# Two sweeps over each weight unit: high weights first, low weights after, in a decoder trunk of split fp32r products

**Profiler page.** The page is one execution under the profiler, slowest core; times in us unless marked ns, Lnnn a source line. Parts: engine busy times, 40 slices in busy tenths (PEclk is TensorE's granted clock), DMA queues, the critical chain, the costliest instruction groups (busy, mean ns, idle before and its releaser), DMA issues.

```text
span 1474.1 us, 20756 instructions
## 1 busy us (share of the span) xinstructions
PE 1444.2 (98%) x7688; PEld 1221.5 (83%) x7688; DVE 1267.1 (86%) x1546; ACT 921.1 (62%) x941; POOL 8.2 (1%) x28
## 2 busy tenths in 40 slices
PE   8999989999999999998999999999999999999998
PEld 7977778999989977776888888888888888888887
DVE  7999997866547878986889999999999999999997
ACT  6654535444345646445777777777777777777774
POOL 0000000000000000000000000000000000000000
PEclk9999999999999999999999999999999999999999
DMA  7553344565555433553999999999999999999993
GB/s 264 167 171 115 127 159 158 179 207 181 189 171 158 158 117 113 172 200 143 339 377 361 350 365 352 366 363 347 363 356 357 362 340 366 361 374 365 360 366 131
DMA packets 106308, 385.82 MB, mean 262 GB/s; under 512 B 6272, under 2 KB 48512, under 8 KB 72448
## 3 DMA queue, kind: packets, MB, share of 16 engines
q1 hardware_dynamic: 106240, 384.92, 72.8%
HBM read 383.84 MB, written 1.05 MB: 261 GB/s over the span
## 4 chain that ended last, share of the span: by engine, by line
PE 78%; DVE 7%; issue 1%; ACT 1%; DVEq 0%; POOLq 0%; POOL 0%; ACTq 0%
PE bank L1690 24%; PE bank L1692 24%; PE bank L1691 24%; DVE low L1157 1%; PE bank L2280 1%; PE bank L2227 1%; PE bank L2259 1%; PE bank L1769 1%; PE bank L1828 1%; PE bank L1950 1%; DVE bu L1134 1%; DVE low L1161 1%; ACT high L561 0%; PE bank L1709 0%; DVE tmp L1112 0%
## 5 line engine op out<-in xcount | busy, mean ns | idle before, releaser
L553 ACT ACTIVATE high<-raw 128x2048 fp32r<-128x2048 f32 x99 | 189.8, 1917 | 271.1 <-PE bank L1692 258.9
L1161 DVE TENSOR_TENSOR low<-raw,high 128x2048 fp32r<-128x2048 f32 x132 | 302.2, 2292 | 33.6 <-ACT high L561 33.2
L1161 DVE TENSOR_TENSOR low<-raw_odd,high 128x2048 fp32r<-128x2048 f32 x131 | 299.7, 2292 | 33.9 <-ACT high L561 33.5
L1690 PE MATMUL bank<-high,hT_hi 128*128 128x512 f32 (+1 forms) x848 | 317.8, 375 | 4.3 <-DVE low L1157 4.1
L1692 PE MATMUL bank<-low,hT_hi 128*128 128x512 f32 (+1 forms) x848 | 310.8, 367 | 0.0
L1691 PE MATMUL bank<-high,hT_lo 128*128 128x512 f32 (+1 forms) x848 | 310.7, 366 | 0.0
L1157 DVE TENSOR_TENSOR low<-raw,high 128x2048 fp32r<-128x2048 f32 x99 | 226.1, 2287 | 70.6 <-ACT high L553 70.4
L561 ACT ACTIVATE high<-raw 128x2048 fp32r<-128x2048 f32 x132 | 252.3, 1914 | 33.5 <-PE bank L1692 33.5
L561 ACT ACTIVATE high<-raw_odd 128x2048 fp32r<-128x2048 f32 x131 | 250.3, 1915 | 26.1 <-PE bank L1692 26.1
L1690 PE MATMUL bank<-high,ys_hi 128*128 128x512 f32 x504 | 198.5, 394 | 0.4 <-DVE low L1161 0.4
L1691 PE MATMUL bank<-high,ys_lo 128*128 128x512 f32 x504 | 196.9, 391 | 0.0
(11 more groups left out here) (304 smaller groups left out, 1828.0 us busy)
## 6 DMA issues: line engine op xcount, KB each, us to landing
raw<-moe_w_dram SPq DMA_DIRECT2D x132, 1024.0 KB, 5.0
raw_odd<-moe_w_dram SPq DMA_DIRECT2D x132, 1024.0 KB, 5.0
raw<-w_in_dram SPq DMA_DIRECT2D x50, 1024.0 KB, 5.1
raw<-ffn_w_dram SPq DMA_DIRECT2D x33, 1024.0 KB, 5.1
raw<-w_branch_dram SPq DMA_DIRECT2D x8, 1024.0 KB, 5.0
raw<-w_out_dram SPq DMA_DIRECT2D x8, 1024.0 KB, 4.9
X<-x_dram SPq DMA_DIRECT2D x2, 512.0 KB, 4.1
out_dram<-X SPq DMA_DIRECT2D x4, 256.0 KB, 3.0
```

What stands on the lines that cost most here:

```text
L553: act.activation(high[:, s, :], raw[:, s, :], ACT.Copy).then_inc(hi_ready[s], 1)
L1161: tt(low[:, kind, :], (raw, raw_odd)[odd][:, kind, :], high[:, kind, :].bitcast(F32), ALU.subtract).then_inc(moe_lo[kind], 1)
L1690: pe.matmul(dst, w[0], m[0], start=start, stop=False, skip_group_check=True)
```

**Old kernel.**

| what | value |
|---|---|
| time, median of 3 (range) | 1476.18 us (1476.09 to 1478.52) |
| profiled execution: time, span | 1475.93 us, 1474.1 us |
| TensorE busy, matmuls | 1444.2 us (98%), 7688 |
| TensorE weight loads | 7688, 83% |
| VectorE busy | 1267.1 us (86%) |
| ScalarE busy | 921.1 us (62%) |
| DMA | 385.82 MB, mean 262 GB/s |
| mean granted TensorE clock | 0.995 of full |

**Reference program.**

```python
D_MODEL, SEQ, DEPTH, D_FF, N_EXPERTS, TOP_K = 1024, 256, 2, 2816, 8, 2

def reference(x, ...):
    for i in range(DEPTH):
        h = rms_norm(x, g_mix[i])
        proj = h @ w_in[i]                      # 256-wide branches, attention inputs, 4 x 1024 gate logits
        ...                                     # S5, forgetting attention, convolution, stick-breaking attention
        gates = jax.nn.sigmoid(gate_logit.reshape(bsz, seq, N_BRANCH, D_MODEL))
        merged = jnp.sum(gates * jnp.einsum("blnc,ncd->blnd", ys, w_branch[i]), axis=2)
        x = x + merged @ w_out[i]
        h = rms_norm(x, g_ffn[i])
        if i % 2 == 0:
            ffn = (silu(h @ w1) * (h @ w3)) @ w2
        else:                                   # the same for 8 experts, each row to its top 2
            ffn = moe_ffn(h, router_w[j], router_b[j], moe_w1[j], moe_w3[j], moe_w2[j])
        x = x + ffn
```

**Change tried.** The order of the products in a unit. Before, the three matmuls of a tile followed each other. Now TensorE waits for `high`, runs high weights with the high and the low rows over all tiles, then waits for `low` and runs low weights with the high rows over all tiles. This holds for channel_rows, token_rows, wide_rows (per half of 512 columns where a unit has two), the dense and the expert down products, and the experts' hidden products. The first and last units of a stage (first_channel_rows, first_wide_rows, last_wide_rows, down_end) keep their order. `used`, `moe_used` and the events of a row block hang on the last low product as before on the last product.

```diff
@@ -1702,6 +1702,15 @@
                 pe.wait_ge(lo_ready[s], u.earlier(j) + 1)
                 return s
 
+            def arrive_high(u, j):
+
+                s = u.slot(j)
+                pe.wait_ge(hi_ready[s], u.earlier(j) + 1)
+                return s
+
+            def term(dst, w, m, start=False):
+                return pe.matmul(dst, w, m, start=start, stop=False, skip_group_check=True)
+
             hT = (hT_hi, hT_lo)
             everything = slice(None)
 
@@ -1750,12 +1759,18 @@
             def channel_rows(u, j, dst):
 
 
-                s = arrive(u, j)
-                w = parts(s, KT)
+                s = arrive_high(u, j)
+                w_hi, w_lo = parts(s, KT)
                 for c in range(2):
+                    to, cols = dst[:, c * SEQ:(c + 1) * SEQ], slice(c * P, (c + 1) * P)
                     for k in range(KT):
-                        ins = product(dst[:, c * SEQ:(c + 1) * SEQ], cut(w, everything, k, slice(c * P, (c + 1) * P)),
-                                      cut(hT, everything, k, everything), k == 0, k == KT - 1)
+                        term(to, w_hi[:, k, cols], hT_hi[:, k, :], c + k == 0)
+                        term(to, w_hi[:, k, cols], hT_lo[:, k, :])
+                arrive(u, j)
+                for c in range(2):
+                    to, cols = dst[:, c * SEQ:(c + 1) * SEQ], slice(c * P, (c + 1) * P)
+                    for k in range(KT):
+                        ins = term(to, w_lo[:, k, cols], hT_hi[:, k, :])
                 return ins, s
 
             def first_channel_rows(u, j, dst, t, split_late):
@@ -1790,27 +1805,40 @@
 
             def token_rows(u, j, dst):
 
-                s = arrive(u, j)
-                w = parts(s, KT)
+                s = arrive_high(u, j)
+                w_hi, w_lo = parts(s, KT)
                 for b in range(NB):
+                    to, rows = dst[:, b * DB:(b + 1) * DB], slice(b * P, (b + 1) * P)
                     for k in range(KT):
-                        ins = product(dst[:, b * DB:(b + 1) * DB], cut(hT, everything, k, slice(b * P, (b + 1) * P)),
-                                      cut(w, everything, k, everything), k == 0, k == KT - 1)
+                        term(to, hT_hi[:, k, rows], w_hi[:, k, :], b + k == 0)
+                        term(to, hT_lo[:, k, rows], w_hi[:, k, :])
+                arrive(u, j)
+                for b in range(NB):
+                    to, rows = dst[:, b * DB:(b + 1) * DB], slice(b * P, (b + 1) * P)
+                    for k in range(KT):
+                        ins = term(to, hT_hi[:, k, rows], w_lo[:, k, :])
                 return ins, s
 
             def wide_rows(u, j, nk, k0, last_k, lhs, dst, events=None, free=None):
 
-                s = arrive(u, j)
+                s = arrive_high(u, j)
                 n = UNIT // nk // 512
-                w = parts(s, nk)
+                w_hi, w_lo = parts(s, nk)
                 for half in range(n):
+                    cols = slice(half * 512, (half + 1) * 512)
                     for b in range(NB):
                         if free:
                             free(half, b)
+                        rows = slice(b * P, (b + 1) * P)
                         for k in range(nk):
-                            ins = product(dst(half, b), cut(lhs, everything, k0 + k, slice(b * P, (b + 1) * P)),
-                                          cut(w, everything, k, slice(half * 512, (half + 1) * 512)),
-                                          k0 + k == 0, k0 + k == last_k)
+                            term(dst(half, b), lhs[0][:, k0 + k, rows], w_hi[:, k, cols], k0 + k == 0)
+                            term(dst(half, b), lhs[1][:, k0 + k, rows], w_hi[:, k, cols])
+                    if half == 0:
+                        arrive(u, j)
+                    for b in range(NB):
+                        rows = slice(b * P, (b + 1) * P)
+                        for k in range(nk):
+                            ins = term(dst(half, b), lhs[0][:, k0 + k, rows], w_lo[:, k, cols])
                         last = half == n - 1 and b == NB - 1
                         if events and not last:
                             ins.then_inc(events, 1)
@@ -2166,20 +2194,22 @@
                     def down(u, j, c, odd, first, last):
 
                         pe.wait_ge(g_lo, c + 1)
-                        s = arrive(u, j)
-                        w = parts(s, 2)
                         g = (ys_hi[:, odd, :, :], ys_lo[:, odd, :, :])
                         if last:
                             ins, s = last_wide_rows(u, j, 0, g, 4)
                             ins.then_inc(used[s], 1)
                             return
-                        for half in range(2):
-                            for b in range(NB):
-                                for f in range(2):
-                                    ins = product(bank[4 + 2 * half + b][:, :],
-                                                  cut(g, everything, f, slice(b * P, (b + 1) * P)),
-                                                  cut(w, everything, f, slice(half * 512, (half + 1) * 512)),
-                                                  first and f == 0, last and f == 1)
+                        s = arrive_high(u, j)
+                        w_hi, w_lo = parts(s, 2)
+                        places = [(half, b, f) for half in range(2) for b in range(NB) for f in range(2)]
+                        for half, b, f in places:
+                            to, cols = bank[4 + 2 * half + b][:, :], slice(half * 512, (half + 1) * 512)
+                            term(to, g[0][:, f, b * P:(b + 1) * P], w_hi[:, f, cols], first and f == 0)
+                            term(to, g[1][:, f, b * P:(b + 1) * P], w_hi[:, f, cols])
+                        arrive(u, j)
+                        for half, b, f in places:
+                            to, cols = bank[4 + 2 * half + b][:, :], slice(half * 512, (half + 1) * 512)
+                            ins = term(to, g[0][:, f, b * P:(b + 1) * P], w_lo[:, f, cols])
                         ins.then_inc(used[s], 1)
 
                     u = Units(DENSE0)
@@ -2266,12 +2296,16 @@
 
                 if rows is not None:
                     pe.wait_ge(side_done, rows)
-                pe.wait_ge(moe_lo[kind], g + 1)
-                w = parts(kind, KT // 2)
+                pe.wait_ge(moe_hi[kind], g + 1)
+                w_hi, w_lo = parts(kind, KT // 2)
+                rows = slice(p * P, (p + 1) * P)
                 for j in range(KT // 2):
                     k = kind * KT // 2 + j
-                    ins = product(bank[odd][:, :], cut(slots, everything, k, slice(p * P, (p + 1) * P)),
-                                  cut(w, everything, j, everything), k == 0, k == KT - 1)
+                    term(bank[odd][:, :], slots[0][:, k, rows], w_hi[:, j, :], k == 0)
+                    term(bank[odd][:, :], slots[1][:, k, rows], w_hi[:, j, :])
+                pe.wait_ge(moe_lo[kind], g + 1)
+                for j in range(KT // 2):
+                    ins = term(bank[odd][:, :], slots[0][:, kind * KT // 2 + j, rows], w_lo[:, j, :])
                 ins.then_inc(moe_used[kind], 1)
 
             def turn_hidden(g, odd):
@@ -2283,14 +2317,16 @@
             def down(g, odd, first, last):
 
                 pe.wait_ge(moe_g_lo, g + 1)
+                pe.wait_ge(moe_hi[2], g + 1)
+                w_hi, w_lo = parts(2, 2)
+                places = [(f, slice(f * P, (f + 1) * P), half, slice(half * 512, (half + 1) * 512))
+                          for f in range(2) for half in range(2)]
+                for f, rows, half, cols in places:
+                    term(bank[4 + half][:, :], ys_hi[:, odd, 0, rows], w_hi[:, f, cols], first and f == 0)
+                    term(bank[4 + half][:, :], ys_lo[:, odd, 0, rows], w_hi[:, f, cols])
                 pe.wait_ge(moe_lo[2], g + 1)
-                w = parts(2, 2)
-                h = (ys_hi[:, odd, 0, :], ys_lo[:, odd, 0, :])
-                for f in range(2):
-                    for half in range(2):
-                        ins = product(bank[4 + half][:, :], cut(h, everything, slice(f * P, (f + 1) * P)),
-                                      cut(w, everything, f, slice(half * 512, (half + 1) * 512)),
-                                      first and f == 0, last and f == 1)
+                for f, rows, half, cols in places:
+                    ins = term(bank[4 + half][:, :], ys_hi[:, odd, 0, rows], w_lo[:, f, cols])
                 ins.then_inc(moe_used[2], 1)
 
             def down_end(n, g, odd):
```

**Estimate beforehand.** The prediction took TensorE to bound the kernel nearly everywhere the change acts. About 1 us gained, with about as much given back by later row-block events and the clock, made 1475.8 us, range 1471.0 to 1480.5.

**Effect.** The kernel needs nearly the same time, 0.22% more.

| what | before | after |
|---|---|---|
| time, median of 16 runs each (range) | 1476.54 us (1475.41 to 1479.81) | 1480.27 us (1478.00 to 1482.63) |
| ratio after / before, 95% interval | | 1.0022, [1.0015, 1.0030] |
| profiled execution: time, span | 1475.93, 1474.1 us | 1478.65, 1476.9 us |
| TensorE busy, matmuls | 1444.2 us, 7688 | 1445.3 us, 7688 |

What follows compares the result with a forecast made beforehand.

Steps and rivals of the forecast that it cites:

- the 3.2 us wait for the low weights: Mixer, at 197.90: the high sweep covers this wait, but TensorE then waits for VectorE, leaving about 0.4 us gained.
- 0.9 us in a branch unit: First row block of a branch unit: its events come 0.9 us later, giving back part of the gain.
- 0.4 us at the first units: First units: starting on the high weights gains 0.4 us.
- 0.4 at the end of the first mixer: End of the first mixer: about 0.4 us of gain should be left once TensorE waits for VectorE.
- 0.4 in the second layer: Second layer: some 0.4 us gained, part of a summed gain of about 1 us.
- next to nothing for the clock: New idle time of TensorE may cost clock; with the later row-block events it gives back about 1 us.
- the slower case that it named: Extra wait in some 350 units at 15 ns each, or three or four 1.4 us clock drops: 1481 us; chance 0.22.
- TensorE bounds this stage: Expert stage: TensorE is busy 260.00 of 260.00 us at full clock; only 0.4 us of low-half idle can go.

**Why the prediction was wrong, and where it was right.**

**What the change costs, and where.** The kernel became slower by 0.22% (3.3 us; 3.7 us by the medians), and the traces show why, at the end of the mixers. The half-clock stretch of TensorE moved to a place where nothing absorbs it (1.55 us, layer 0), and the first row block of the last branch unit is finished four products later (0.87 us in each of the two layers). Up to that point VectorE sets the pace and did not wait for TensorE, so an operand that TensorE delivers late makes the kernel late. With the branch units alone back in tile order the kernel was 2.2 us faster than the changed one, with the idle wait of TensorE filled by matmuls 2.8 us faster, with both 5.1 us faster, 1475.21 us: no longer to be told from the 1476.5 us of before (ratio 0.9993, interval 0.9985 to 1.0002).

**First loss: idle time was moved, and the clock with it.** The prediction said that the 3.2 us wait for the low weights would turn into a wait for VectorE. It did: TensorE ran ahead and stood 3.38 us ahead of the gated linear unit, whose operand VectorE wrote at 211.35 us instead of 211.32. Before, the stall came at 197.90 us, so early that TensorE, slow stretch included, still waited another 0.49 us for VectorE at 206.56 us; it cost nothing at the end. A run with the same mixer, in whose trace the clock did not fall there, bears this out: TensorE waited 1.91 us at that later point and VectorE got nothing earlier. Now the slow stretch (granted clock 0.50, the eight products of the gated linear unit in 3.16 us instead of 1.57) lies behind the last point where TensorE waits for VectorE, with the 48 products of a gate and a branch unit still to run. The last branch started at 220.92 us instead of 219.36, 1.56 us later. Eighteen filler matmuls in the idle time kept the clock at 1.00, and the 1.5 us were gone from the trace. The Trainium skill, TensorE: Matmul & The Clock Gate, section "The HAM clock gate (the "warmup" mystery)", gives the same two levels, 1.2 GHz for an idle array and 2.4 GHz for a busy one. The trace agrees, with 0.50 of full clock behind the 3.38 us of idle time.

**Second loss: the first row block is finished later.** The prediction put this at 0.9 us in a branch unit, which the trace bears out: the first block is complete after 10 of 12 products instead of 6, 4 x 0.23 = 0.9 us. The gated sum of the last branch, which VectorE starts with it, began 0.87 us later in each layer, and with the branch units in tile order again it did not. The price was right and the count was wrong: the prediction took it once, though it falls on the path in both layers, 1.7 us.

**The failed steps: gains that never came, and losses that were too small.** The prediction summed gains of 0.4 us at the first units, 0.4 at the end of the first mixer and 0.4 in the second layer. None of the three reached VectorE. Its instructions started 0.09 us later than in the kernel before at 87 us and 0.03 us later at 217.5, and in layer 1 the delay stayed near 2.4 us until the last branch (2.36 just before it). The units that start early end in a wait for VectorE, whose order and load are the same. Against these gains the prediction set about 1 us of losses: 0.9 us for the row block, once, and next to nothing for the clock, which it named. Measured were 2 x 0.87 us for the row block and 1.55 us for the clock, 3.3 us. So the sum that came out at no change was wrong on both sides. With gains of zero and losses of 3.3 us the 1476.5 us of before become 1479.8; measured 1480.27. That the range of 1471.0 to 1480.5 us still held the time is owed to its width, and the slower case that it named, 1481 us, comes near partly by luck. It asked for three or four new clock drops at 1.4 us each; the trace shows two, 1.55 us in the first mixer and 1.3 us in the second expert step, with 1.0 us gained against them where the clock was higher in the products that gather the experts' rows.

**Right: the expert stage stays as it is.** The prediction said that TensorE bounds this stage, half of the span, and that little can go there. With two sweeps in that stage alone the kernel took 1475.66 us (ratio 0.9997, interval 0.9988 to 1.0006), and its start times against the kernel before moved by 0.03 us between 712 and 1218 us. A second wait in each of its 264 units costs nothing that shows, against the 15 ns each of the named slower case. Some 0.3 us were gained at each of two changes of expert, where the kernel before waited 0.2 us for low weights, and 0.3 us at an early step.

**What stays open.** The profiled pair accounts for its own 2.8 us: the losses of 3.3 us are joined by 1.0 us gained up to the first expert step, with gather products that took 5.55 instead of 6.79 us, by 1.3 us lost in the second step (clock 0.66 instead of 1.00 between 702 and 707 us) and by 0.7 us gained at the two changes of expert. The fillers were worth 1.5 us in the traces and 2.8 us in the medians, both with and without the branch edit. Part of this may be chance, as the interval of each ratio is about 1.3 us wide to either side. But the mean granted clock of the single executions points to another part. It was 0.994 to 0.998 (median 0.995) in the changed kernel and 0.996 to 0.999 (median 0.998) with the fillers. Within one kernel it goes with the time: with the branch units in tile order, five executions at 0.997 took 1475.4 to 1477.2 us and four at 0.993 took 1479.3 to 1481.2. So other executions have more slow stretches than the profiled one, and the fillers seem to prevent more than the one seen; where those stretches lie is not known.

**What to carry to other kernels.**

Starting an engine's unit earlier gained nothing here, because the next engine in the loop was full: follow that engine's own instructions, and take as gain only what moves them. When products are reordered, count for each consumer after how many products its first piece is complete, not when the whole unit is. And a stall that is moved to a later place takes its clock drop along: ask what follows it, and fill it with harmless matmuls if the path runs there.

**What the runs showed of the hardware that was not expected.**

The clock of one and the same stretch differs between kernels that do the same work in it. The 32 gather products ahead of the experts took 6.79 us before (clock 0.50 over most of them), 5.55 after and 4.07 (clock 1.00) with two sweeps in the expert stage alone, and the second expert step, behind a 2.0 us wait in all of them, at 1.00 in five kernels and at 0.66 in one. Each shifts what follows by about 1 us, a third of the effect studied. The same holds for a stretch of the first mixer: behind a 1.8 us wait near 150 us the clock was at 1.00 in the kernel before and at 0.50 for some 3 us with two sweeps in the expert stage alone.

In the execution with the filled wait, the whole expert stage ran slightly slower at a granted clock that reads 1.00. The same two ScalarE instructions, before:

```profile
706.80 0.38 ACT L940 ACTIVATE moe_act<-bank 128x256 f32<-128x256 f32 x1 [1.07 <-PE bank L1692]
...
1259.43 0.39 ACT L940 ACTIVATE moe_act<-bank 128x256 f32<-128x256 f32 x1 [0.74 <-PE bank L1692]
```

and with the filled wait:

```profile
707.75 0.39 ACT L940 ACTIVATE moe_act<-bank 128x256 f32<-128x256 f32 x1 [0.74 <-PE bank L1712]
...
1261.68 0.39 ACT L940 ACTIVATE moe_act<-bank 128x256 f32<-128x256 f32 x1 [0.74 <-PE bank L1712]
```

552.63 us became 553.93 us, 0.24% more, evenly spread. The other executions show nothing of it, and what causes it is not known.
